# A two-layer decoder step on one core: boundaries with three units, column-tiled square sums and no GpSimd

## The chip, the cores and the metric

The kernel runs on one core of a Trainium2 chip. The metric is the device time of one execution in microseconds. The engines are named as the profile names them: PE (TensorE), DVE (VectorE), ACT (ScalarE), POOL (GpSimd), SP (SyncE, which here only issues DMAs).

## The reference

A trunk of two layers over 512 prompt rows and 8 x 4 sample rows (T = 544 rows together, width 1024). Each layer is a mixer and then a ConvFFN, each with a norm before and a norm after it:

```python
def rms_norm(x, g):
    x32 = x.astype(jnp.float32)
    y = x32 * lax.rsqrt(jnp.mean(x32 * x32, axis=-1, keepdims=True) + EPS) * g.astype(jnp.float32)
    return y.astype(x.dtype)
...
def conv_ffn(xn, prev, w_up, conv_w, w_down):
    a, b = jnp.split(xn @ w_up, 2, axis=-1)
    a, new_prev = causal_dwconv(a, prev, conv_w)
    return (jax.nn.gelu(a) * b) @ w_down, new_prev
...
    for l in range(DEPTH):
        h = rms_norm(x, p['norm_mix_pre'][l])
        ...
        x = x + rms_norm(mix, p['norm_mix_post'][l])
        h = rms_norm(x, p['norm_ffn_pre'][l])
        fo, fs = conv_ffn(h, ffn_prev[l], p['w_ffn_up'][l], p['ffn_conv_w'][l], p['w_ffn_down'][l])
        x = x + rms_norm(fo, p['norm_ffn_post'][l])
```

Layer 0's mixer is a gated short convolution beside a sliding-window attention. Layer 1's is a gated linear recurrence (HGRN2) with eight heads. So the program has eight matrix phases: in_ab, out_ab, up0, down0, in_c, out_c, up1, down1, and norms between them.

## The kernel before

Everything is held transposed: x is `[128, 8, 544]`, eight tiles of 128 features by 544 rows. A **unit** is one output tile of 128 features of a phase. Its weights (128 x 1024) come by one DMA from the SP queue into one of four `raw` buffers, and are then split into a high and a low part: ACT casts (`w_hi`, L696), DVE subtracts (`w_lo`, L1039), one half unit at a time. A half is four weight tiles. The split weights lie in two slots, and unit n uses slot n % 2. Each product takes three passes of PE (`h_hi` by `w_hi`, `h_lo` by `w_hi`, `h_hi` by `w_lo`) on two column blocks of 272, so a half is 24 matmuls and a unit is 48 (`half`, L365). A unit is accumulated in one of two accumulators (`acc`, two PSUM banks each). The other four banks are `A`, for everything else.

The order on every engine is written out by hand. Each engine has its own program, and semaphores join them. `half_done` counts finished halves, `hi_ready` and `lo_ready` count split halves, `evac` counts accumulators that DVE has read.

A **boundary** lies between two phases, ahead of in_ab, up0, in_c and up1 (the first has no norm after it). It goes like this:

- `stats` (L410): PE sums the squares of the last output over the features with a matrix of ones. ACT makes the reciprocal root (`norm_root`, L708 and L710).
- `boundary`: for each of the eight tiles k, `mix` is scaled by the root (L1235 on DVE for even k, L1541 on POOL for odd k), x is updated (L1240, DVE), ACT writes `h_hi` (L716) and the square of x into one of two scratch buffers (L724), POOL adds that square to a running sum (L1557, L1547), DVE writes `h_lo` (L1047). A POOL sum that is late holds ACT's next square, and so its next `h_hi`.
- `keep_warm`: PE runs 14 matmuls on ones, whose result nobody reads (L373).
- `first_pair`: PE takes the tiles k as they come, for the first two units of the next phase together (96 matmuls), and then runs `stats` for the new norm. Nothing is normalised ahead of the product: the first two units are copied out raw (L1076), and are multiplied by the new root, `rstd`, once it is there (L1261 in up, L1401 in in_c). Later units are multiplied as they are read.
- Units 2 and 3 follow on PE, while DVE, ACT and POOL go through the first unit's chain: convolution, gelu, product with the gate (L1261 to L1268 in up), or the decays of the first head (L1401 to L1494 in in_c). The splits of the halves 8 and 9, which are unit 4's weights, stand behind that chain on ACT and on DVE.

In in_c, `hgrn_tick` puts the recurrence between the halves. In its tick 6 of the first head PE runs `keep_warm(20)` and then the transposes of `kd` (L632) and of the values (L638).

Of the kernel before, what the change touches and what calls it, by code (L numbers as in the profile page):

```python
# [36 lines left out]
P = 128  # L37
# [32 lines left out]
RESCALED = {"in_ab": 0, "up0": 2, "in_c": 4, "up1": 6}  # L70

# [24 lines left out]
HALF = (KFH + 1) // 2 * P  # L96

# [43 lines left out]
def build(nc, dram):  # L141
# [11 lines left out]
    with ctx:  # L153
# [16 lines left out]
        w_hi = [sb(f"w_hi{i}", [P, KFH * P], F32R) for i in range(2)]  # L170
        w_lo = [sb(f"w_lo{i}", [P, KFH * P], F32R) for i in range(2)]
# [5 lines left out]
        with ExitStack() as at:  # L177
            mix = sb("mix", [P, KD, T], F32, at)
            over = sb("mix_rest", [P, KD, T], F32, at)

            with ExitStack() as a:
# [46 lines left out]
        acc = [ctx.enter_context(nc.psum_tensor(f"acc{i}", [P, 2, 512], F32)) for i in range(2)]  # L228
        A = [bank(f"aux{i}") for i in range(4)]
# [5 lines left out]
        half_done = sem("half_done")  # L235

# [20 lines left out]
        mix_scaled = sem("mix_scaled")  # L257
        stat_done = sem("stat_done")
        rstd_ready = sem("rstd_ready")
        rescaled = sem("rescaled")  # L260
        sp_ready = sem("sp_ready")
        tap_ready = sem("tap_ready")
# [49 lines left out]
        def _(sp_q):  # L312
# [10 lines left out]
            for name, units, kt_ in PHASES:  # L323
# [16 lines left out]
                with sp_q.Fori(0, units // 4) as i:  # L340
                    for u in range(4):
                        unit(name, u, i)
            for k in range(KD):
                sp_q.wait_ge(x_new, 3 * KD + k + 1)
                sp_q.dma_start(dram["o_x"][:, k, :], x[:, k, :]).then_inc(x_out, 16)
            sp_q.wait_ge(x_out, 16 * KD)


        @block.tensor
        def _(pe):  # L350
            def half(m, off, out, moving, kt_base, start, stop, tile_waits=None, ks=None, signal=1):

                n, half_, _, kts = half_of(m + off if isinstance(off, int) else m)
                slot = n % 2
                if ks is None or 0 in ks:
                    pe.wait_ge(lo_ready, m + 1 + off)
                for k in ks or range(kts):
                    cols = slice(half_ * HALF + k * P, half_ * HALF + (k + 1) * P)
# [8 lines left out]
                if signal:  # L367
                    mm.then_inc(half_done, signal)

            def keep_warm(n):  # L370

                for _ in range(n):
                    pe.matmul(A[3][:, 0:P], ones[:], ones[:], start=True, stop=True)  # L373
# [14 lines left out]
            def first_pair(name, norm):  # L388
# [5 lines left out]
                for k in range(8):  # L394
                    e = k // 4
                    for u in range(2):

                        half(m + 2 * u + e, 0, u, h, 4 * e, e == 0, e == 1, tile_ready(norm // 2) if u == 0 else None,
                             ks=[k % 4], signal={(0, 3): 1, (0, 7): 1, (1, 7): 2}.get((u, k), 0))
                stats(norm)  # L400

            def stats(norm):

                for src, ready, count in ((S[2], sq_added, KD - 1), (S[1], sq_ready, KD)):
                    for t in range(2):
                        if src is S[1] and t == 0 and norm % 2:
                            pe.wait_ge(sq_cols, (norm + 1) // 2)
                        else:
                            pe.wait_ge(ready, count * (norm + 1))
                        mm = pe.matmul(A[t][:, 0:H], ones[:], src[:, t * H:(t + 1) * H], start=src is S[2],  # L410
# [90 lines left out]
            first_pair("in_ab", 0)  # L501
            pe.wait_ge(const_in, 48)
            for u in range(2, 18):
                pe.wait_ge(evac, u - 1)
                for e in range(2):
                    m = 2 * u + e
                    half(m, 0, u % 2, h, 4 * e, e == 0, e == 1)
                    for f in extra.get(m, []):
# [19 lines left out]
            def ffn(layer):  # L528
# [3 lines left out]
                def up(i, units):  # L532
                    for u in units:
                        pe.wait_ge(evac, TILE0[name] + u - 1 + 4 * i)
                        for e in range(2):
                            half(2 * (UNIT0[name] + u) + e, 8 * i, u % 2, h, 4 * e, e == 0, e == 1)

                first_pair(name, norm)
                up(0, (2, 3))
# [1247 lines left out]
```

## Time and profile before

| what | value |
|---|---|
| median of 3 runs (lowest, highest) | 1488.95 us (1488.82, 1490.62) |
| span of the profiled execution | 1489.4 us |
| PE, PEld busy | 1409.5 us (95%), 1373.8 us (92%) |
| DVE, ACT, POOL busy | 868.8 us (58%), 557.0 us (37%), 318.5 us (21%) |
| mean granted clock of TensorE | 0.968 |
| chain that ended last | PE 76%, DVE 15%, issue 4%, ACT 3% |

A row of a timeline is the start and the length in us, the engine, the line, the operation, what it writes and reads with its shape, how many like it in a row, and in brackets how long the engine was idle before it and who released it. Matmuls are pipelined: the next one starts before the last has ended, so the distance of two starts is what counts. Matmuls on plain fp32 (those with `ones`) leave two records each. The profile gives no time around the span of that execution, and its span is 0.45 us over the median of the runs.

### The profile page before, as it was taken

How to read it: one execution, taken by the hardware profiler on the slowest of the kernel's cores; microseconds unless marked ns; L12 is line 12 of the kernel's file. 1: busy time of each engine (PE TensorE's matmuls, PEld its weight loads, DVE VectorE, ACT ScalarE, POOL GpSimd, SP SyncE). 2: the span in 40 equal slices, each digit the busy share in tenths (PEclk: the TensorE clock that was granted, in tenths of full speed). 3: DMA queues.
4: the chain of work that ended last, by engine and by line, in shares of the span. 5: the costliest groups of instructions: out<-in, count | busy, mean ns of one | idle time of the engine just before them, and what ended most of it. 6: DMA issues, size and time to landing. Idle time of an engine off the chain costs nothing.

```text
span 1489.4 us, 27801 instructions
## 1 busy us (share of the span) xinstructions
PE 1409.5 (95%) x10712; PEld 1373.8 (92%) x10712; DVE 868.8 (58%) x1319; ACT 557.0 (37%) x1022; POOL 318.5 (21%) x405
## 2 busy tenths in 40 slices
PE   8899998999999999978999999989799999999995
PEld 8887897999999999978999988889799999999995
DVE  6356538665656522278777878864766556553224
ACT  5234334433333322235444444433443333332221
POOL 2123224111111100143222222221511111111002
PEclk9989998999999999999999999989899999999998
DMA  7311121322222322221222222222122232233211
GB/s 261 90 44 55 58 86 39 89 84 87 95 85 84 117 97 79 76 70 57 73 86 86 73 70 75 70 73 87 44 75 95 87 96 85 84 111 110 78 39 60
DMA packets 38527, 123.33 MB, mean 83 GB/s; under 512 B 4104, under 2 KB 9864, under 8 KB 38344
## 3 DMA queue, kind: packets, MB, share of 16 engines
q1 hardware_dynamic: 31888, 110.74, 23.3%
q10 hardware_dynamic: 6408, 11.38, 2.0%
q8 instruction: 39, 0.64, 0.2%
q0 software_dynamic: 176, 0.44, 0.1%
q14 instruction: 16, 0.13, 0.0%
HBM read 113.98 MB, written 8.57 MB: 82 GB/s over the span
## 4 chain that ended last, share of the span: by engine, by line
PE 76%; DVE 15%; issue 4%; ACT 3%; ACTq 1%; DMA 0%; DVEq 0%; POOL 0%; SPq 0%
PE acc L365 68%; PE aux L577 2%; DVE w_lo L1039 2%; DVE x L1240 2%; PE aux L614 1%; DVE lev L1337 1%; DVE mix L1235 1%; PE acc L383 1%; DVE v_s L1492 1%; DVE scratch L1443 1%; DVE h_lo L1047 1%; DVE lev L1331 1%; PE aux L488 1%; DVE c_E L1494 1%; PE aux L468 1%
## 5 line engine op out<-in xcount | busy, mean ns | idle before, releaser
L1039 DVE TENSOR_TENSOR w_lo<-raw,w_hi 128x512 fp32r<-128x512 f32 (+1 forms) x372 | 320.6, 864 | 400.9 <-ACT w_hi L696 400.1
L365 PE MATMUL acc<-h_hi,w_hi 128*128 128x272 f32 x2208 | 477.4, 298 | 27.7 <-DVE h_lo L1047 22.9
L365 PE MATMUL acc<-h_hi,w_lo 128*128 128x272 f32 x2208 | 465.9, 293 | 0.0
L365 PE MATMUL acc<-h_lo,w_hi 128*128 128x272 f32 x2208 | 465.4, 293 | 0.0
L696 ACT CAST w_hi<-raw 128x512 fp32r<-128x512 f32 (+1 forms) x372 | 238.4, 643 | 425.4 <-PE acc L365 412.0
L365 PEld LDWEIGHTS acc<-h_hi,w_hi 128*128 128x128 f32 x2208 | 356.0, 193 | 37.7 <-issue 17.2
L365 PEld LDWEIGHTS acc<-h_lo,w_hi 128*128 128x128 f32 x2208 | 356.8, 194 | 0.0
L365 PEld LDWEIGHTS acc<-h_hi,w_lo 128*128 128x128 f32 x2208 | 354.7, 194 | 0.0
L365 PE MATMUL acc<-g_hi,w_lo 128*128 128x272 f32 x684 | 141.6, 288 | 0.0
L365 PE MATMUL acc<-g_hi,w_hi 128*128 128x272 f32 x684 | 141.4, 288 | 0.0
L365 PE MATMUL acc<-g_lo,w_hi 128*128 128x272 f32 x684 | 141.0, 288 | 0.0
L365 PEld LDWEIGHTS acc<-g_hi,w_hi 128*128 128x128 f32 x684 | 107.6, 188 | 0.0
L365 PEld LDWEIGHTS acc<-g_lo,w_hi 128*128 128x128 f32 x684 | 107.5, 189 | 0.0
L365 PEld LDWEIGHTS acc<-g_hi,w_lo 128*128 128x128 f32 x684 | 106.7, 189 | 0.0
L1547 POOL TENSOR_TENSOR scratch<-scratch 128x544 f32<-128x544 f32 x40 | 60.0, 1499 | 211.6 <-ACT scratch L829 195.7
L1634 POOL TENSOR_TENSOR scratch<-scratch,rstd 128x544 f32<-128x544 f32 x44 | 60.0, 1363 | 169.1 <-ACT scratch L887 169.1
L887 ACT ACTIVATE scratch<-scratch 128x544 f32<-128x544 f32 x44 | 29.0, 659 | 112.2 <-DVE scratch L1060 112.2
L893 ACT CAST g_hi<-scratch 128x544 f32 (+1 forms) x44 | 28.5, 647 | 98.0 <-DVE scratch L1290 93.7
L1575 POOL COPY sp<-st_f 128x16 f32 (+1 forms) x44 | 8.8, 200 | 256.1 <-DVE scratch L1284 243.0
L883 ACT ACTIVATE scratch<-scratch,vec 128x544 f32<-128x544 f32 x44 | 33.0, 751 | 65.7 <-DVE scratch L1284 64.0
L1292 DVE TENSOR_TENSOR g_lo<-scratch,g_hi 128x544 f32 (+1 forms) x42 | 30.5, 726 | 38.3 <-ACT g_hi L893 38.3
L365 PE MATMUL acc<-y_hi,w_hi 128*128 128x272 f32 x240 | 51.1, 294 | 1.7 <-DVE y_lo L1448 1.6
(244 smaller groups left out, 1669.4 us busy)
## 6 DMA issues: line engine op xcount, KB each, us to landing
raw<-in_w_up SPq DMA_DIRECT2D x88, 512.0 KB, 3.5
raw<-in_w_down SPq DMA_DIRECT2D x32, 704.0 KB, 4.0
raw<-in_w_in_c SPq DMA_DIRECT2D x32, 512.0 KB, 3.5
raw<-in_w_in_ab SPq DMA_DIRECT2D x18, 512.0 KB, 3.6
raw<-in_w_out_ab SPq DMA_DIRECT2D x8, 512.0 KB, 3.6
S<-in_state ACTq DMA_DIRECT2D x8, 512.0 KB, 4.2
o_ss<-Snew ACTq DMA_DIRECT2D x8, 512.0 KB, 2.6
raw<-in_w_out_c SPq DMA_DIRECT2D x8, 512.0 KB, 3.5
```

The lines of the kernel that those rows point to most:

```text
L365: mm = pe.matmul(acc[out][:, t, 0:H], w[slot][:, cols], mv[:, kk_, t * H:(t + 1) * H], start=start and k == 0 and q == 0, stop=stop and k ...
L383: mm = pe.matmul(acc[1][:, t, 0:H], w[n % 2][:, cols], mv[:, kt_base + k, t * H:(t + 1) * H], start=False, stop=k == kts - 1 and q == 2)
L577: mm = pe.matmul(out, lhs[:, cs], moving, start=True, stop=True)
L696: act.copy(w_hi[n % 2][:, h_ * HALF:h_ * HALF + kts * P], raw[n % 4][:, cols]).then_inc(hi_ready, 1)
L883: act.activation(S[1][:], S[0][:], ACT.Copy, scale=vec[:, bass.ds(w + u + 2 * i, 1)]).then_inc(tap_ready, 1)
L887: act.activation(S[2][:], S[1][:], ACT.Gelu_apprx_tanh).then_inc(act_done, 1)
L893: act.copy(g_hi[:, u + 2 * i, :], S[3][:]).then_inc(g_hi_ready, 1)
L1039: dve.tensor_tensor(w_lo[n % 2][:, to], raw[n % 4][:, cols], w_hi[n % 2][:, to], ALU.subtract).then_inc(lo_ready, 1)
L1240: dve.scalar_tensor_tensor(x[:, k, :], mix[:, k, :], col(pg, k), x[:, k, :], ALU.mult, ALU.add).then_inc(x_new, 1)
L1292: dve.tensor_tensor(g_lo[:, j, :], S[3][:], g_hi[:, j, :], ALU.subtract).then_inc(g_ready, 1)
L1547: pool.tensor_tensor(S[2][:], S[2][:], S[e][:], ALU.add).then_inc(sq_added, 1)
L1634: pool.tensor_tensor(S[2][:], S[2][:], rstd[:], ALU.mult).then_inc(gate_ready, 1)
```

## The change

- The first group of a phase has three units. The third has weight slots of its own (`w_hi2`, `w_lo2`; `slot_of`). The splits of units 1 and 2 of the next phase are moved ahead of the end of the phase before (`group_splits`). PE takes unit 2 first for the last tile.
- Squares of x go to a buffer of their own, `sq`, for all eight tiles. PE sums them in `square_sums`: each product with 32 columns of ones goes to one of four column tiles, four squares after tile 5 and four in tile 7. ACT and DVE copy the sums from PSUM (`sums_out`, `first_pair`), and two more matmuls add up the partitions (`pre_stats`), between the halves of unit 3.
- POOL does no work in boundaries: no scaling of `mix`, no sums of squares ahead of a phase. DVE scales all eight tiles. POOL still sums the squares of the phases' outputs.
- The four spare banks are now accumulators 2 and 3, of which `A` is a view. Up uses four accumulators in turn (`UP_ACC`). `keep_warm` writes into accumulator 2.
- The outputs of the convolution states are issued by SP, ahead of `o_x`, and no longer by POOL.

```diff
+GROUPS = ("in_ab", "up0", "in_c", "up1")
+UP_ACC = (0, 3, 2, 1)
+def slot_of(n, fixed=True):
+
+    for name in GROUPS:
+        if fixed and n - UNIT0[name] == 1:
+            return 2
+        if fixed and n - UNIT0[name] == 2:
+            return (n + 1) % 2
+    return n % 2
...
-            return {0: (), 1: (5, 6), 2: ()}.get(t, (t + 4,)) if first else (t + 4,)
+            return {0: (), 1: (6, 7), 2: (), 3: ()}.get(t, (t + 4,)) if first else (t + 4,)
...
-            def first_pair(name, norm):
+            def first_group(name, norm):
 
                 m = 2 * UNIT0[name]
                 if TILE0[name]:
                     keep_warm(14)
                     pe.wait_ge(evac, TILE0[name])
                 for k in range(8):
+                    d = k // 4
+                    for u in ((0, 1, 2) if k < 7 else (2, 0, 1)):
+
+                        half(m + 2 * u + d, 0, u, h, 4 * d, d == 0, d == 1, tile_ready(norm // 2), ks=[k % 4],
+                             signal={(0, 3): 1, (0, 7): 1, (1, 7): 4}.get((u, k), 0), also=third_done if (u, k) == (2, 7) else None)
+                        if (u, k) == (2, 5):
+                            square_sums(norm, 0)
+                        if (u, k) == (2, 7):
+                            square_sums(norm, 1)
+            def square_sums(norm, d):
+
+                if d == 0 and norm:
+                    pe.wait_ge(rstd_ready, 2 * norm)
+                for j in range(4):
+                    pe.wait_ge(sq_ready, KD * norm + 4 * d + j + 1)
+                    for t in range(2):
+                        mm = pe.matmul(A[2 + t][32 * j:32 * j + 32, 0:H], ones[:, 0:32], sq[:, 4 * d + j, t * H:(t + 1) * H],
+                                       start=d == 0, stop=d == 1)
+                if d:
+                    mm.then_inc(sq_summed, 1)
+
+            def pre_stats(norm):
+
+                for t in range(2):
+                    pe.wait_ge(sums_taken, norm + 1 + t)
+                    pe.matmul(A[2 + t][:, 0:H], ones[:], S[2][:, t * H:(t + 1) * H], start=True, stop=True
+                              ).then_inc(stat_done, 1)
...
+                first_group(name, norm)
+                pe.wait_ge(evac, TILE0[name] + 2)
+                for e in range(2):
+                    half(2 * (UNIT0[name] + 3) + e, 0, 1, h, 4 * e, e == 0, e == 1)
+                    if e == 0:
+                        pre_stats(norm)
+                pe.wait_ge(rstd_ready, 2 * (norm + 1))
+                with pe.Fori(1, KF // 2) as i:
+                    for u in range(4):
+                        pe.wait_ge(evac, TILE0[name] + u - 3 + 4 * i)
                         for e in range(2):
+                            half(2 * (UNIT0[name] + u) + e, 8 * i, UP_ACC[u], h, 4 * e, e == 0, e == 1)
...
                         if prev is None:
+                            pe.wait_ge(rstd_ready, 10)
+                            pe.wait_ge(evac, tile("in_c", 2))
                             keep_warm(20)
                         pe.wait_ge(C["kd_ready"], cur + 1)
...
-                    if name == "in_ab" and k < 2:
+                    if name == "in_ab" and k < 3:
                         split(2 * k, 0)
                         split(2 * k + 1, 0)
-                    if k == (7 if name == "in_ab" else 6):
-                        split(2 * UNIT0[name] + 4, 0)
-                    buffer_free(2 * pre, k)
-                    act.activation(S[k % 2][:], x[:, k, :], ACT.Square).then_inc(sq_ready, 1)
+                    act.activation(sq[:, k, :], x[:, k, :], ACT.Square).then_inc(sq_ready, 1)
...
+            def first_pair(name, norm, outs):
 
                 m = 2 * UNIT0[name]
+                split(m + 6, 0)
+                dve.wait_ge(sq_summed, norm // 2 + 1)
+                dve.wait_ge(sums_taken, norm + 1)
+                dve.tensor_copy(S[2][:, H:T], A[3][:, 0:H]).then_inc(sums_taken, 1)
                 for u, out in enumerate(outs):
-                    dve.wait_ge(half_done, m + 2 * u + 2)
+                    dve.wait_ge(half_done, m + (2, 6)[u])
                     dve.tensor_copy(tok2(out), acc_v[u]).then_inc(evac, 1)
-                for q in halves_at(1, True):
-                    split(m + q, 0)
+                split(m + 7, 0)
                 dve.wait_ge(evac, TILE0[name] + 2)
...
                 for k in range(KD):
-                    if k % 2 == 0:
-                        step.mark(dve.tensor_tensor(mix[:, k, :], mix[:, k, :], S[3][:], ALU.mult))
-                    else:
-                        dve.wait_ge(mix_scaled, KD // 2 * (pre - 1) + 1 + k // 2)
-                    lo(k - 2)
+                    step.mark(dve.tensor_tensor(mix[:, k, :], mix[:, k, :], S[3][:], ALU.mult))
+                    if k == 2 and pre < 4:
+                        split(2 * UNIT0[name] + 5, 0)
+                    lo(k - 1)
```

**DVE at the first unit of up0.** The rows run from the copy of the first two units out of PSUM to the splits of unit 4 (`w_lo` is one split half, `scratch<-scratch,rstd` the first unit's product with the root, `g_lo` the end of its chain). Before:

```order
L1076 COPY scratch<-acc 128x544 x2
L1039 TENSOR_TENSOR w_lo<-raw,w_hi 128x512 x2
L1261 TENSOR_TENSOR scratch<-scratch,rstd 128x544
L1056 SCALAR_TENSOR_TENSOR scratch<-scratch,vec 128x511
L1057 SCALAR_TENSOR_TENSOR scratch<-sp,vec,scratch 128x32
L1059 SCALAR_TENSOR_TENSOR scratch<-scratch,vec 128x510
L1060 SCALAR_TENSOR_TENSOR scratch<-sp,vec,scratch 128x32
L1039 TENSOR_TENSOR w_lo<-raw,w_hi 128x512
L1266 TENSOR_TENSOR scratch<-scratch 128x544
L1268 TENSOR_TENSOR g_lo<-scratch,g_hi 128x544
L1039 TENSOR_TENSOR w_lo<-raw,w_hi 128x512 x2
```

and in the changed kernel:

```order
L1128 TENSOR_TENSOR w_lo<-raw,w_hi 128x512
L1165 COPY scratch<-acc 128x272
L1168 COPY scratch<-acc 128x544 x2
L1128 TENSOR_TENSOR w_lo<-raw,w_hi 128x512
L1353 TENSOR_TENSOR scratch<-scratch,rstd 128x544
L1145 SCALAR_TENSOR_TENSOR scratch<-scratch,vec 128x511
L1146 SCALAR_TENSOR_TENSOR scratch<-sp,vec,scratch 128x32
L1148 SCALAR_TENSOR_TENSOR scratch<-scratch,vec 128x510
L1149 SCALAR_TENSOR_TENSOR scratch<-sp,vec,scratch 128x32
L1357 TENSOR_TENSOR scratch<-scratch 128x544
L1359 TENSOR_TENSOR g_lo<-scratch,g_hi 128x544
L1128 TENSOR_TENSOR w_lo<-raw,w_hi 128x512 x2
```

The split inside the chain (half 7) has moved ahead of the product with `rstd`. The last row, the halves 8 and 9 of unit 4, stands where it stood: behind `g_lo`.

**PE at tick 6 of the first head of in_c.** The rows run from the last matmuls of unit 3's first half to the transposes (`c_kd` are the decayed keys, `c_vv` the values, `ones` the matrix of ones). Before:

```order
L365 MATMUL acc<-h_hi,w_lo 128x272 x2
L373 MATMUL aux<-ones 128x128 x20
L632 MATMUL aux<-ident,c_kd 128x128 [waits kd_ready]
L632 MATMUL aux<-ident,c_kd 128x128 x3
L633 MATMUL aux<-ident,c_kd 32x128
L638 MATMUL aux<-ident,c_vv 128x128 [waits kdT_copied,evac]
```

and in the changed kernel:

```order
L391 MATMUL acc<-h_hi,w_lo 128x272 x2
L449 MATMUL acc<-scratch,ones 128x272 [waits sums_taken] x2
L401 MATMUL acc<-ones 128x128 [waits evac,rstd_ready]
L401 MATMUL acc<-ones 128x128 x19
L689 MATMUL acc<-ident,c_kd 128x128 [waits kd_ready]
L689 MATMUL acc<-ident,c_kd 128x128 x3
```

The twenty matmuls on ones now have a wait in front of them: for the root and for the reading of the values' accumulator (unit 2), into which they write.

## Rows read from the trace of the kernel before

**Rows 1.** Chain in order of time: start us, us, what (up0 and down0)
```profile
277.26 363.31 PE acc L365 x2898
```

**Rows 2.** Timeline of PE around the boundary ahead of up0
```profile
228.34 3.29 PE L373 MATMUL aux<-ones 128*128 128x128 f32 x28
235.71 0.79 PE L365 MATMUL acc<-h_hi,w_hi 128*128 128x272 f32 x2 [4.08 <-DVE h_lo L1047]
236.31 0.66 PE L365 MATMUL acc<-h_lo,w_hi 128*128 128x272 f32 x2
236.76 0.65 PE L365 MATMUL acc<-h_hi,w_lo 128*128 128x272 f32 x2
...
256.45 2.00 PE L410 MATMUL aux<-scratch,ones 128*128 128x272 f32 x8
258.08 0.61 PE L365 MATMUL acc<-h_hi,w_hi 128*128 128x272 f32 x2
...
277.26 0.51 PE L365 MATMUL acc<-h_hi,w_hi 128*128 128x272 f32 x2 [0.79 <-DVE scratch L1290]
```

**Rows 3.** Timeline of DVE, the same boundary
```profile
229.97 0.72 DVE L1235 TENSOR_TENSOR mix<-mix,scratch 128x544 f32<-128x544 f32 x1 [1.12 <-ACT scratch L710]
230.73 3.51 DVE L1240 SCALAR_TENSOR_TENSOR x<-mix,vec,x 128x544 f32<-128x544 f32 x2
...
251.43 0.77 DVE L1240 SCALAR_TENSOR_TENSOR x<-mix,vec,x 128x544 f32<-128x544 f32 x1
252.13 0.77 DVE L1047 SCALAR_TENSOR_TENSOR h_lo<-x,vec,h_hi 128x544 fp32r<-128x544 f32 x1
253.34 1.37 DVE L1047 SCALAR_TENSOR_TENSOR h_lo<-x,vec,h_hi 128x544 fp32r<-128x544 f32 x1 [0.44 <-ACT h_hi L716]
```

**Rows 4.** Timeline of POOL and of ACT, the same boundary and behind it
```profile
230.01 3.65 POOL L1541 TENSOR_TENSOR mix<-mix,scratch 128x544 f32<-128x544 f32 x2 [6.42 <-ACT scratch L710]
...
232.50 0.75 ACT L716 ACTIVATE h_hi<-x,vec 128x544 fp32r<-128x544 f32 x1 [2.57 <-DVE x L1240]
...
267.33 1.14 ACT L696 CAST w_hi<-raw 128x512 fp32r<-128x512 f32 x2
```

**Rows 5.** Windows of 1 us, PE: us, busy (records), granted clock, DMA share, GB/s
```profile
235.00:236.00 1.00, 0.29 (x1) 0.50 0.00 0
...
240.00:241.00 1.00, 1.00 (x6) 0.50 0.00 0
241.00:242.00 1.00, 0.49 (x3) 0.71 0.00 0
```

**Rows 6.** Timeline of DVE after the first pair of up0
```profile
259.92 0.73 DVE L1261 TENSOR_TENSOR scratch<-scratch,rstd 128x544 f32<-128x544 f32 x1 [1.34 <-ACT rstd L710]
...
268.10 1.29 DVE L1039 TENSOR_TENSOR w_lo<-raw,w_hi 128x512 fp32r<-128x512 f32 x2
```

**Rows 7.** Timeline of PE in in_ab: eight products in four column tiles, and what follows
```profile
54.41 0.66 PE L441 MATMUL aux<-kc,qbd 128*32 128x132 f32 x16
55.00 0.52 PE L365 MATMUL acc<-h_hi,w_hi 128*128 128x272 f32 x2
```

**Rows 8.** Timeline of PE and of DVE in the first head of in_c
```profile
684.88 4.62 PE L373 MATMUL aux<-ones 128*128 128x128 f32 x40
689.34 0.60 PE L632 MATMUL aux<-ident,c_kd 128*128 128x128 f32 x4
694.00 1.09 PE L638 MATMUL aux<-ident,c_vv 128*128 128x128 f32 x4 [3.96 <-DVE kt_s L1367]
...
691.11 0.71 DVE L1405 TENSOR_TENSOR c_vv<-acc,rstd 128x544 f32<-128x544 f32 x1
```

**Rows 9.** Start: timeline of PE, and the third unit's weights from issue to landing
```profile
10.64 0.82 PE L365 MATMUL acc<-h_hi,w_hi 128*128 128x272 f32 x2 [2.89 <-DVE w_lo L1039]
...
L319 SPq DMA_DIRECT2D raw<-in_w_in_ab x1: 498/498/498, 5.9 to 5.9; - x1
...
DMA to landing us min/median/max: 7.9/7.9/7.9
```

**Rows 10.** Timeline at the end, DVE
```profile
1474.12 0.73 DVE L1235 TENSOR_TENSOR mix<-mix,scratch 128x544 f32<-128x544 f32 x1 [2.75 <-ACT scratch L710]
...
1485.43 1.48 DVE L1240 SCALAR_TENSOR_TENSOR x<-mix,vec,x 128x544 f32<-128x544 f32 x2
```

More of the change, by code:

```diff
@@ L342, in _ @@
                         unit(name, u, i)
+            sp_q.wait_ge(sp_ready, CA + 2 * KF)
+            sp_q.wait_ge(tails_out, CA + 2 * KF)
+            for out, state in (("o_ca", tail_a), ("o_cs", st_a), ("o_fp", tail_f), ("o_fs", st_f)):
+                sp_q.dma_start(dram[out], state[:]).then_inc(conv_states_out, 16)
             for k in range(KD):
@@ L346, in _, with half @@
             sp_q.wait_ge(x_out, 16 * KD)
+            sp_q.wait_ge(conv_states_out, 16 * 4)
         @block.tensor
         def _(pe):
-            def half(m, off, out, moving, kt_base, start, stop, tile_waits=None, ks=None, signal=1):
+            def half(m, off, out, moving, kt_base, start, stop, tile_waits=None, ks=None, signal=1, also=None):
                 n, half_, _, kts = half_of(m + off if isinstance(off, int) else m)
-                slot = n % 2
+                slot = slot_of(n, isinstance(off, int))
                 if ks is None or 0 in ks:
@@ L368, in half @@
                     mm.then_inc(half_done, signal)
+                if also is not None:
+                    mm.then_inc(also, 1)
             def keep_warm(n):
                 for _ in range(n):
-                    pe.matmul(A[3][:, 0:P], ones[:], ones[:], start=True, stop=True)
+                    pe.matmul(A[1][:, 0:P], ones[:], ones[:], start=True, stop=True)
             def last_half(m, moving, kt_base):
@@ L405, in stats @@
                     for t in range(2):
-                        if src is S[1] and t == 0 and norm % 2:
-                            pe.wait_ge(sq_cols, (norm + 1) // 2)
-                        else:
-                            pe.wait_ge(ready, count * (norm + 1))
-                        mm = pe.matmul(A[t][:, 0:H], ones[:], src[:, t * H:(t + 1) * H], start=src is S[2],
+                        if src is S[1] and t == 0:
+                            pe.wait_ge(sq_cols, done + 1)
+                        else:
+                            pe.wait_ge(ready, count)
@@ L411, in stats @@
+                        mm = pe.matmul(A[2 + t][:, 0:H], ones[:], src[:, t * H:(t + 1) * H], start=src is S[2],
                                        stop=src is S[1])
@@ L500, in _ @@
             keep_warm(12)
[L501 to L504, printed above, removed]
+            first_group("in_ab", 0)
+            for u in range(3, 18):
+                pe.wait_ge(evac, 2 if u < 5 else u - 1)
                 for e in range(2):
@@ L652, in head @@
                         half(2 * (UNIT0["in_c"] + u) + e, 8 * hd, u % 2, h, 4 * e, e == 0, e == 1)
+                        if prev is None and e == 0:
+                            pre_stats(4)
                         hgrn_tick(2 * u + e, prev, hd)
[L655 to L656 removed]
+            first_group("in_c", 4)
+            head(0, None, (3,))
             with pe.Fori(1, HEADS) as hd:
@@ L906, in down @@
                         for t in range(4):
+                            if last and t == 2 and layer == 0:
+                                group_splits(2 * UNIT0["in_c"])
                             if last and t == 3:
                                 last_out(3 + 4 * layer)
-                            split(2 * UNIT0[name] + 4 * e + t + 4 + s_off, 8 * i if s_off == 0 else 0)
+                                if layer == 0:
+                                    split(2 * UNIT0["in_c"] + 5, 0)
+                            elif not last or t < 2:
+                                split(2 * UNIT0[name] + 4 * e + t + 4 + s_off, 8 * i if s_off == 0 else 0)
                         if not last:
@@ L1308, in down @@
                         for t in range(4):
-                            if t == 3 and e == 1 and s_off > 0:
+                            last = e == 1 and s_off > 0
+                            if last and t == 3 and layer == 0:
+                                group_splits(2 * UNIT0["in_c"])
+                            if t == 3 and last:
                                 last_out(2 * UNIT0[name] + 8 + s_off, 2 + 2 * layer)
```

197 lines of the change are left out of this document (94 added, 103 removed).

## Prediction

> **What bounds the kernel now.** I read the page's shares first, then the chain in order of time, then the timelines of one boundary on each engine. PE is busy 95% of the span. In up and down one piece of the chain holds 2898 matmuls in 363.31 us, 0.1254 us each, with nothing between them [rows 1]: there PE alone sets the time, and only fewer matmuls would help. What can be won lies in the boundaries. The last matmuls on ones begin at 228.34 and take 3.29 us, the first pair begins at 235.71, 4.08 us of idle time later, and is done at 256.45 [rows 2]: 96 matmuls worth 12.0 us took 20.7.
>
> The boundary's own chain starts when DVE scales the first tile, at 229.97 [rows 3]. Two causes stretch it. Where POOL works beside it, an update of x takes 1.75 us (3.51 for two) against 0.77 where POOL is idle [rows 3, 4]. And the clock falls: PE idles, the granted clock is then 0.50 [rows 5], which is 1.2 GHz, and two matmuls start 0.45 us apart instead of 0.25 [rows 2], until 241.5: 5.8 us after PE came back.
>
> The last thing to see lies behind the boundary. The root is there at 259.92, the first unit's chain follows, and only behind it, at 268.10, DVE splits unit 4's weights, 1.29 us for two halves [rows 6]. PE has units 2 and 3 to do in that time, from 258.08 to 270.1, and then unit 4 to 276.1. It loses 0.79 us once, ahead of unit 5 [rows 2], because DVE has not yet read unit 3's accumulator.
>
> **The boundary with POOL out of it.** From the rows without POOL: x takes 0.77, ACT's `h_hi` 0.75 behind it, `h_lo` starts then and holds DVE 0.70 before the next x [rows 3, 4]. That is 2.30 us per tile, plus one split (0.65). The first `h_lo` ends at 233.1 instead of 235.7, the last at 249.5 instead of 254.7. Three units need 18 matmuls per tile, 2.26 us at full clock: PE just keeps pace. It idles 1.5 us instead of 4.1, so I take the clock to stay high.
>
> **Column-tiled sums.** No row has 272 columns in column tiles. Sixteen records of 132 columns in column tiles of 32 run from 54.41 to 55.00, 0.59 us [rows 7]. Four plain products of 272 columns take 1.63 us from 256.45 to 258.08 [rows 2], at most 0.41 to 0.46 each. Wholly concurrent and scaled by columns, `square_sums` takes 0.59 x 272/132 = 1.2 us; one after another, 8 x 0.45 = 3.6. I take 1.2, the row's own rate, and keep 0.9 and 3.6 as bounds.
>
> The Trainium skill ("TensorE: Matmul & The Clock Gate", Measured speedup vs the span model) states 2.38 times for three column tiles; by that it would be 1.5 us, and the whole 2 to 3 us slower than my sum. No run here shows that case. It also says there, under The mechanism, that matmuls start strictly in program order; the code's order puts both column blocks of one tile behind each other, against this change.
>
> **Up0, step by step.** Tiles 0 to 5 are done at 247.2, sums 248.4, tile 6 at 250.7, unit 2's part of tile 7 at 251.4, sums 252.6, units 0 and 1 at 254.1. So 144 matmuls are done at 254.1; before, that stood at 264.1 (258.08 + 6.02). Ten microseconds of PE work have moved ahead. But the root does not come earlier. Behind the sums stand a copy on ACT and one on DVE (0.5 each), the reading of two accumulators (1.4; unit 3 starts at 255.0), three microseconds of unit 3, `pre_stats` (0.92, two of the products above) and the rest of the root's 1.84 (258.08 to 259.92 [rows 2, 6]): it comes at 260.4, 0.5 later than before. The chain of the first unit loses the split in its middle and saves 0.4. Unit 4's first half is split at 268.8, as it was.
>
> PE, though, has only unit 3 left and is done with it at 262.0. **It stands idle for 6.8 us ahead of unit 4**, where it used to work. Four accumulators don't help, since weights are what is missing. Idle so long, it falls to half clock again; 3.4 to 5.8 us of that cost 1.7 to 2.9, I take 2.2. Unit 5 then begins at 268.8 + 6.0 + 2.2 = 277.0, against 277.26: **-0.3 us**. The same in up1, **-0.3**. Bounds: -2.5 with a clock that stays high, +4 with one that falls in the group as well.
>
> **In_c.** The same boundary, 417.6 us later. The root comes 0.5 to 0.8 later, and the values are read by 692.1 (before, from 691.11 [rows 8]). Now comes the new wait: the twenty matmuls on ones ran from 684.88 in time that was idle; now they may start only at 692.1. At full clock they take 4.46 us (684.88 to 689.34 [rows 8]); behind 15 us of idle time they begin at half, 6.9. So the transposes of the keys begin at 699.1 instead of 689.34. ACT and DVE wait for them in order: the values' transposes, 694.00 before, begin at 701.2. What follows on PE ran partly at half clock before and won't now, but DVE's queue (differences, states) moves with it by 7. I take **+6.5**; +9 if the clock stays low, +3 if it never fell and DVE catches up.
>
> **The start.** PE was never short of work here after 10.64 [rows 9], so moved work wins nothing. The third unit's weights are issued at 5.9 and land 7.9 us later, at 13.8 [rows 9]; a cast (0.6 [rows 4]) and a subtraction (0.65 [rows 6]) later, PE can go on at 15.2, having done 12 matmuls of tile 0 by 12.0. ACT's later tiles are queued behind that cast. The 132 others take 20 at half clock (4.6 us) and 112 at full (14.0), with sums 2.4: 36.2. Then 0.9 of waiting, unit 3 with `pre_stats` (6.9), and the splits behind the root: unit 4 begins at 44.8. Before it was 24.6 + 1.6 + 12.0 = 38.2. **+6.5**; bounds +3.5 (weights early, full clock) and +9.
>
> **The end.** DVE had 1474.12 to 1486.9 [rows 10]. Alone, eight pairs of 0.76 + 0.70 make 11.7: **-1.0**. The state outputs on SP stand ahead of outputs that aren't ready for hundreds of microseconds: nothing; if SP were late, each would cost under 1 us.
>
> **Sum.** 6.5 - 0.3 + 6.5 - 0.3 - 1.0 = +11.4 on the execution's span of 1489.4: 1500.8. The span is 0.45 over the median, so 1500.4.
>
> **Rivals.**
> - *Faster: PE's work was the bound and the moved work counts.* Unit 4's weights would have to be split before 262.0, so that PE never waits for the chain. Then each up boundary wins 264.1 - 254.1 less 0.9 and 0.9, some 8 us, in_c nothing: 1489 + 12 - 16 = 1485 with my other losses, 1473 without them. For it: PE is 95% busy and the chain names it for 76%. Against it: the order of DVE, which splits unit 4 behind `g_lo`. It decides at 6.8 us of idle time: any less of it is gain. Chance 0.16.
> - *The sums run in program order, or one after another.* Then each boundary's root is late by 3.5 to 4.8, four times: +14 to +19, 1514 to 1520. For it: two column blocks per tile in a row. Against it: [rows 7]. Chance 0.12.
> - *Nothing, within 3 us.* The third slot, the free POOL and the fewer stalls each change what they should, but losses at the start and in in_c are half of mine and the up boundaries give 3 each: 1489. Chance 0.12.
> - *The four accumulators do nothing*, since the only wait on them is 0.79 us. I hold this to be so in every case.
>
> **How the numbers follow.** My own case has 0.60 and spans 1493 to 1510 by its bounds. The range reaches to the case without effect below and to the start of the late sums above: 1486 to 1515, with some 0.2 left out. Under 0.2% (3 us) a measurement of this kernel can't tell from no change. Faster 0.16, same 0.12, slower 0.72.
>
> **What would show it.** In the changed trace: x and `h_lo` at 0.77 in all boundaries; `h_hi` every 2.3 us; the first group of up0 done some 2 us before 256.4 with 144 matmuls; a gap of 5 to 8 us on PE ahead of unit 4, ended by a `w_lo`, and half clock behind it; in in_c twenty matmuls on ones behind the reading of the values, and 10 us and more without PE ahead of them; at the start unit 4 at 44 to 46. I am wrong if PE has no gap ahead of unit 4, or if the sums take over 2 us each.

## The result, and the profile after

| what | before | after |
|---|---|---|
| median (lowest, highest) | 1489.2 us (1488.82, 1490.62), 4 runs | 1504.23 us (1502.6, 1504.78), 4 runs |
| ratio, with its 95% interval | | 1.0095 (1.0083 to 1.0106) |
| span of the profiled execution | 1489.4 us | 1502.8 us |
| PE, DVE, ACT, POOL busy | 1409.5, 868.8, 557.0, 318.5 us | 1408.8, 843.2, 557.2, 247.6 us |

The change costs 15.0 us, about 1%. The forecast was 1500.4, in a range of 1486 to 1515. PE is as busy as before and POOL does 71 us less; neither tells where the time went. From the page of the changed kernel, the busy times and the chain:

```profile
PE 1408.8 (94%) x10824; PEld 1368.0 (91%) x10824; DVE 843.2 (56%) x1339; ACT 557.2 (37%) x1026; POOL 247.6 (16%) x361
...
PE 79%; DVE 12%; issue 3%; ACT 3%; ACTq 1%; DMA 0%; SPq 0%; POOL 0%; DVEq 0%; POOLq 0%
```

The chain has 3% less of DVE and 3% more of PE: inside the boundaries DVE's slow updates of x are gone, as meant.

To find the stages, take one landmark that every version has: the first matmul of `last_half`, which ends each output phase (in the changed kernel it stands at 230.30, 646.81, 1063.66 and 1481.43 us). The distances between them are the stages, each read from one profiled execution:

| stage | before | after | difference | predicted |
|---|---|---|---|---|
| start, to out_ab's last half | 223.48 | 230.30 | +6.8 | +6.5 |
| up0 and down0, with their boundary | 416.93 | 416.51 | -0.4 | -0.3 |
| in_c and out_c | 409.73 | 416.85 | +7.1 | +6.5 |
| up1 and down1 | 416.80 | 417.77 | +1.0 | -0.3 |
| end | 22.46 | 21.37 | -1.1 | -1.0 |

How far is one such number to be trusted? The runs further below tell. Where their edits leave up0 alone, up0 took 416.5 to 418.0 us, and where they leave in_c alone, in_c took 415.2 to 417.9. A difference of up to 1.5 us in up0 and 2.7 in in_c can thus be chance.

**Up0.** The chain of waits of the changed kernel in order of time, from the root of out_ab's norm on (start, length, what):

```profile
236.78 0.73 DVE mix L1330
...
237.54 0.80 DVE x L1335
...
238.36 0.76 ACT h_hi L785
...
239.14 0.80 DVE h_lo L1136
...
240.08 2.50 PE acc L391 x18
...
242.61 11.75 PE acc L391 x90
254.36 1.07 PE acc L440 x16
255.44 3.22 PE acc L391 x24
258.66 1.07 PE acc L440 x16
259.73 1.72 PE acc L391 x12
...
272.20 1.34 POOL scratch L1708
...
274.99 0.73 DVE g_lo L1359
275.72 0.61 DVE w_lo L1128
...
276.38 23.70 PE acc L391 x177
```

Compare with [rows 2, 3]. DVE, ACT, DVE take 0.8 us each and hand over at once. Ninety matmuls follow in 11.75 us, 0.13 each, and the granted clock is 1.00 from the first tile on. The group of 144 matmuls and both sums are done at 261.4. Then the chain leaves PE: at 276.38 PE comes back, and what let it go is a `w_lo`. PE's own timeline there, first in up0, then in up1 (the bracket is PE's idle time and who ended it):

```profile
276.38 0.82 PE L391 MATMUL acc<-h_hi,w_hi 128*128 128x272 f32 x2 [6.91 <-DVE w_lo L1128]
277.00 0.66 PE L391 MATMUL acc<-h_lo,w_hi 128*128 128x272 f32 x2
...
278.81 0.60 PE L391 MATMUL acc<-h_hi,w_lo 128*128 128x272 f32 x2
279.25 0.41 PE L391 MATMUL acc<-h_hi,w_hi 128*128 128x272 f32 x2
...
1109.67 0.82 PE L391 MATMUL acc<-h_hi,w_hi 128*128 128x272 f32 x2 [6.91 <-DVE w_lo L1128]
1110.29 0.66 PE L391 MATMUL acc<-h_lo,w_hi 128*128 128x272 f32 x2
...
1115.28 0.50 PE L391 MATMUL acc<-h_hi,w_hi 128*128 128x272 f32 x2
1115.62 0.41 PE L391 MATMUL acc<-h_lo,w_hi 128*128 128x272 f32 x2
```

A pair that takes 0.66 us runs at 1.2 GHz, one of 0.41 at 2.4. Behind the same idle time of 6.91 us the half clock lasts 2.9 us in up0 and 5.6 in up1. Half of that is lost: 1.4 and 2.8. This is the difference between -0.4 and +1.0 in the table. It isn't bound to the place: in the run e_warm_bank below, which doesn't touch up, the half clock behind the same 6.91 us lasted 6.2 us in up0, and up0 took 1.5 us more.

**In_c.** PE at tick 6 of the first head (L401 is `keep_warm`):

```profile
700.42 7.31 PE L401 MATMUL acc<-ones 128*128 128x128 f32 x40 [15.45 <-DVE c_vv L1503]
707.56 0.60 PE L689 MATMUL acc<-ident,c_kd 128*128 128x128 f32 x4
...
709.88 0.63 PE L695 MATMUL acc<-ident,c_vv 128*128 128x128 f32 x4 [1.62 <-DVE kt_s L1464]
```

Against [rows 8], less the 6.4 us by which this boundary came late: the transposes of the keys begin at 701.2, not 689.34, those of the values at 703.5, not 694.00. A smaller loss lies ahead of it. The granted clock fell to 0.50 in this boundary's group, for 3.4 us from 658 on, and the group took 23.2 us from its first matmul (657.58) to unit 3 (680.77), where it took 22.2 in up0, and 22.2 in in_c of the runs e_warm_bank and e_split_four.

**The start.** The chain, up to unit 4 at 44.68, with the landing of the third unit's weights first:

```profile
5.72 7.04 DMA raw<-in_w_in_ab
12.79 0.63 ACT w_hi L763
13.44 0.70 DVE w_lo L1128
14.18 14.81 PE acc L391 x96
29.00 1.07 PE acc L440 x16
...
44.68 15.26 PE acc L391 x120
```

The third unit's weights arrive at 12.76, are split, and only then does PE go on. **The end** runs as worked out, an update of x every 1.45 us up to 1500.3:

```profile
1488.60 0.72 DVE L1330 TENSOR_TENSOR mix<-mix,scratch 128x544 f32<-128x544 f32 x1 [2.75 <-ACT scratch L779]
1489.36 0.79 DVE L1335 SCALAR_TENSOR_TENSOR x<-mix,vec,x 128x544 f32<-128x544 f32 x1
...
1499.54 0.79 DVE L1335 SCALAR_TENSOR_TENSOR x<-mix,vec,x 128x544 f32<-128x544 f32 x1
```

### The profile page after: what moved, and what is told of

It reads as the page before. It is cut to its first block, busy times and chain, and to the rows that moved or that the text cites. A ratio compares the mean times of both kernels' runs of the same rounds, so it can differ in the third digit from the quotient of the medians.

```text
span 1502.8 us, 27983 instructions
## 1 busy us (share of the span) xinstructions
PE 1408.8 (94%) x10824; PEld 1368.0 (91%) x10824; DVE 843.2 (56%) x1339; ACT 557.2 (37%) x1026; POOL 247.6 (16%) x361
## 4 chain that ended last, share of the span: by engine, by line
PE 79%; DVE 12%; issue 3%; ACT 3%; ACTq 1%; DMA 0%; SPq 0%; POOL 0%; DVEq 0%; POOLq 0%
PE acc L391 70%; PE acc L632 2%; DVE w_lo L1128 2%; DVE lev L1434 1%; PE acc L669 1%; DVE v_s L1590 1%; PE acc L411 1%; DVE scratch L1541 1%; DVE lev L1428 1%; PE acc L440 1%; DVE c_E L1592 1%; PE acc L539 1%; DVE x L1335 1%; PE acc L519 1%; PE acc L401 0%
## 5 line engine op out<-in xcount | busy, mean ns | idle before, releaser
L391 PEld LDWEIGHTS acc<-h_hi,w_hi 128*128 128x128 f32 x2208 | 352.4, 192 | 39.9 <-DVE w_lo L1128 21.7
L391 PEld LDWEIGHTS acc<-h_lo,w_hi 128*128 128x128 f32 x2208 | 352.6, 191 | 0.0
L391 PEld LDWEIGHTS acc<-h_hi,w_lo 128*128 128x128 f32 x2208 | 350.8, 192 | 0.0
L1644 POOL TENSOR_TENSOR scratch<-scratch 128x544 f32<-128x544 f32 x20 | 27.1, 1356 | 196.3 <-ACT scratch L901 196.3
```

The source lines that it names most:

```text
L391: mm = pe.matmul(acc[out][:, t, 0:H], w[slot][:, cols], mv[:, kk_, t * H:(t + 1) * H], start=start and k == 0 and q == 0, stop=stop and k ...
L1644: pool.tensor_tensor(S[2][:], S[2][:], S[k % 2][:], ALU.add).then_inc(sq_added, 1)
```

## Experiments

Each is the changed kernel with one edit. My theory after the comparison was that three things cost the time: the splits of unit 4 behind the first unit's chain (both up), the matmuls on ones behind the reading of the values (in_c), and the third unit in the start. The rival for all of them was that something behind each wait is late anyway, so that mending it gives little.

### In_c: the matmuls on ones

```diff
                         if prev is None:
                             pe.wait_ge(rstd_ready, 10)
+                            keep_warm(20, 3)
                             pe.wait_ge(evac, tile("in_c", 2))
-                            keep_warm(20)
```

> The changed kernel with in_c's twenty matmuls on ones written into the first half of accumulator 3 and moved ahead of the wait for the values. Theory (the only new wait of in_c is that these matmuls stand behind the reading of the values, because both lie in accumulator 2): they run at about 688, in time that is idle anyway, the transposes of the keys begin at about 700.5 instead of 707.6, out_c's last half comes 7 us earlier, and the whole is 6 to 7 us faster than the changed kernel's 1504.2: 1497.5. Rival (DVE's queue is late by itself, and the transposes wait for it): the transposes move by 7, but what follows on DVE does not, and the whole wins under 2 us: 1502 to 1504.

> The changed kernel without in_c's twenty matmuls on ones (their results are never read). Theory (they only cost time where they now stand): as the run that moves them ahead, 6 to 7 us faster than 1504.2, so 1497.5; the transposes run at half clock for some 5 us more, which costs under 1 us. Rival (the clock that they bring back is worth their time): 1502 to 1504, and the run that moves them to the idle time is 4 us or more faster than this one.

The first (e_warm_bank) came to 1499.6 us, the second (e_warm_none), with `keep_warm(20)` taken out, to 1499.53. The stage in_c fell from 416.85 to 411.96 and 410.21; before the change it was 409.73. So this wait is nearly the whole loss in in_c, and the rival (under 2 us) falls. The medians are 4.6 to 4.7 faster, not 6 to 7. In the first the stage itself gained less than I thought, 4.9. In the second it gained 6.6, of which the median shows 4.7; executions of one kernel lie up to 4 us apart (1497.29 to 1501.3 for the first), so the two can't be told apart. Whether the clock is worth keeping for this stretch was not tested. The first run didn't keep it: its matmuls on ones ran from 687.00 to 691.7, PE then stood idle for 9.22 us, and the granted clock was 0.50 at the transposes (windows of 1 us from 701 on), as in the run without any:

```profile
700.95 1.11 PE L689 MATMUL acc<-ident,c_kd 128*128 128x128 f32 x4 [9.22 <-DVE c_vv L1503]
```

The transposes of the keys still waited for the values in both. In the run without ones:

```profile
700.37 1.08 PE L688 MATMUL acc<-ident,c_kd 128*128 128x128 f32 x4 [15.41 <-DVE c_vv L1502]
```

They go to accumulator 2, in which the values lie, so DVE must have read them. It reads them at 699.56, behind the scan, the keys' decay, three level operations (`lev`) and one split, though it had 0.7 us free at 691.5. The next edit puts the reading there:

```diff
                     dve.tensor_scalar(S[1][:], S[1][:], F_FLOOR, None, ALU.max).then_inc(C["ff_ready"], 1)
+                    if prev is None:
+                        head_out(5, cur)
```

> The kernel without in_c's twenty matmuls on ones (1499.5), with DVE's reading of the values moved from behind two splits and two level steps to the 0.7 us in which it waits for ACT's logarithm. Theory (the transposes of the keys waited for the values at 700.4, while the keys themselves were ready at 696.5): they begin at 696.6, in_c is 3 to 4 us shorter, 1496. Rival (the half clock behind the idle time and DVE's queue take it back): within 1.5 us of 1499.5.

Measured (e_values): 1497.38, 2.2 less. The first transposes now wait for the keys alone; the second ones had moved less:

```profile
695.99 1.09 PE L688 MATMUL acc<-ident,c_kd 128*128 128x128 f32 x4 [11.67 <-POOL c_kd L1729]
...
701.18 1.09 PE L694 MATMUL acc<-ident,c_vv 128*128 128x128 f32 x4 [3.90 <-DVE kt_s L1463]
```

This boundary came 0.6 us earlier in that execution. Less that, the first moved by 3.8 us and the second by 1.5 (from 703.28), since `kt_s` stands in DVE's own queue. At PE's next product of this head (L701, `vt,kt`) the lead was 2.4 us. The stage as a whole went from 410.21 to 409.92, 0.3 only. But on the same product of the later heads, whose code is the same in both runs, this run lies between 0.8 us ahead and 1.1 behind, so one stage time can't tell whether the lead was kept. By the median neither number was met: 2.2 is less than the theory's 3 to 4 and more than the rival's 1.5. That DVE's queue took part of the 3.8 back is shown for the second transposes; for the rest it stays open.

### Up: the splits of units 4 to 6

The first edit moves the splits of the halves 8 to 11. On DVE (ACT has the casts at the places that match):

```diff
                 split(m + 7, 0)
+                if name[:2] == "up":
+                    split(m + 8, 0)
+                    split(m + 9, 0)
                 dve.wait_ge(evac, TILE0[name] + 2)
...
                         dve.tensor_tensor(S[0][:], S[0][:], rstd[:], ALU.mult).then_inc(rescaled, 1)
+                        split(2 * UNIT0[name] + 10, 0)
...
                                 conv(S[0], col(w, j), col(w + KF, j), pair, pair)
+                                if first and u == 0:
+                                    split(2 * UNIT0[name] + 11, 0)
```

> The changed kernel with the splits of units 4 and 5 of up0 and up1 (four halves on ACT and DVE) moved ahead of and between the steps of the first unit's chain. Theory (PE stood idle 6.9 us ahead of unit 4 because its weights were split behind g_lo, and the clock fell over it): no gap ahead of unit 4, unit 5 at about 276 instead of 284 in up0, at most 1 us of waits behind it; each up is 6.5 to 8.5 us shorter, the whole 13 to 17 faster than 1504.2: 1489. Rival (the boundary is bound by the chain of the first units on ACT and DVE, which the moved splits only reorder): the wait moves to unit 6 or later, where DVE is behind, and each up wins under 3 us: 1498 to 1504.

Measured (e_split_four): 1498.96, 5.3 less. Up0 is 2.2 us shorter, up1 2.1. The theory's 1489 was missed by 10 us. The wait ahead of units 4 and 5 is gone, and a new one stands ahead of unit 6. From the chain:

```profile
283.83 1.28 ACT L982
285.13 0.63 ACT w_hi L764
285.78 0.70 DVE w_lo L1133
```

and PE's timeline:

```profile
286.52 0.82 PE L392 MATMUL acc<-h_hi,w_hi 128*128 128x272 f32 x2 [4.70 <-DVE w_lo L1133]
```

L982 loads ACT's table for gelu. The rival had both the place and the time right (1498 to 1504, each up under 3 us). But was that wait one of the chain, or again one of order? The second edit also splits unit 6 inside the second pair's chain (halves 12 and 13). Not shown are the casts on ACT, and the second round of the loop, which is written out on both engines with its own places for the splits:

```diff
                                 dve.tensor_tensor(tok2(S[0][:]), acc_v[UP_ACC[2 * u]], tok2(rstd[:]), ALU.mult
                                                   ).then_inc(evac, 1)
+                                if first:
+                                    split(2 * UNIT0[name] + 12, 0)
...
                                 conv(S[0], col(w, j), col(w + KF, j), pair, pair)
+                                if first:
+                                    split(2 * UNIT0[name] + 11 + 2 * u, 0)
```

> The kernel with four halves split early (1499.0, whose wait had moved to unit 6: 4.7 us, weights again, behind the second pair's chain and a table load on ACT), with unit 6's two halves also split inside that chain. Theory (every wait of the first units is one for weights whose split is queued behind the chain): unit 6 begins without a wait over 1 us, no half clock behind it, each up another 5 to 6 us shorter: 1488 to 1490. Rival (PE then waits for accumulators that the chain of pairs has not read, whose pace is some 8 us per pair against 12 of PE): a wait ahead of unit 7 or 8 of 2 us or more, the whole 1493 or more.

Measured: 1489.23 (ten runs), 15.0 less than the change. Up0 takes 409.68 and up1 409.61, 7 us less than before the change. What is left:

```profile
291.79 0.52 PE L392 MATMUL acc<-h_hi,w_hi 128*128 128x272 f32 x2 [1.17 <-DVE w_lo L1138]
```

So the theory holds: what the change moved ahead is worth 7 us in each up, and it was lost because six halves of weights were split too late, not because the chain is too slow. How the 7 us divide between the third unit, the free GpSimd and the column tiles is not shown: no run undoes the third unit alone. Nor were the early splits tried on the kernel before, whose one wait behind the boundary is 0.79 us [rows 2].

### The four accumulators

```diff
-                        pe.wait_ge(evac, TILE0[name] + u - 3 + 4 * i)
+                        pe.wait_ge(evac, TILE0[name] + u - 1 + 4 * i)
                         for e in range(2):
-                            half(2 * (UNIT0[name] + u) + e, 8 * i, UP_ACC[u], h, 4 * e, e == 0, e == 1)
+                            half(2 * (UNIT0[name] + u) + e, 8 * i, u % 2, h, 4 * e, e == 0, e == 1)
```

> The changed kernel with up's loop back on accumulators 0 and 1 in turn, behind the old wait for the reading of the unit before last. Theory (the four accumulators do nothing in this kernel, because ahead of unit 4 weights are missing and after that PE never waits): the same as the changed kernel, 1504.2 within 2 us, at most 0.8 us more per up ahead of unit 5. Rival (they are what keeps up without waits): over 1506.

> The kernel with four halves split early (1499.0) with up's loop on accumulators 0 and 1. Theory (once weights are early, the next thing that is missing is the accumulator of unit 3, which DVE reads at about 284): unit 5 waits for it, some 5 us, but unit 6 had a wait of 4.7 us for weights that now lies behind this one, so the whole is the same within 2 us: 1497 to 1501. Rival (the waits add): 1505 and more.

Alone, 1505.25, 1.0 more than the change, with ranges that overlap (1504.01 to 1508.02 against 1502.6 to 1504.78). Its trace shows 8.23 us without PE ahead of unit 4 in place of 6.91, in both up, and it is no longer a `w_lo` that ends them:

```profile
277.48 0.82 PE L391 MATMUL acc<-h_hi,w_hi 128*128 128x272 f32 x2 [8.23 <-DVE scratch L1375]
```

Where weights are early, 1504.81, 5.9 us more than with four accumulators (4.0 in up0 and 2.3 in up1 by the stages). Unit 4 then waits until DVE has read unit 2 (L1384), which it starts to do at 275.98:

```profile
276.84 0.81 PE L392 MATMUL acc<-h_hi,w_hi 128*128 128x272 f32 x2 [7.42 <-DVE scratch L1384]
```

My theory for the second was wrong in place and size. I took the wait for one ahead of unit 5, on unit 3's accumulator. It is unit 4 that waits, for unit 2 to be read, and this read also stands behind the chain. The rival's number (1505 and more) was all but met. But the edit itself brings this wait. Unit 2 lies in accumulator 2 and unit 4 goes to accumulator 0, which was read long before; the old condition on `evac` asks for unit 2 all the same. So the runs price the old wait and the two accumulators together: 1.3 us more of idle time per up as the change stands, and 3 us per up as soon as weights are there in time. What the accumulators alone are worth is not shown. Without it unit 5 would, by the order of the reads, wait for unit 3.

### The start

```diff
+                if norm == 0:
+                    order = [(u, k) for k in range(8) for u in range(2)] + [(2, k) for k in range(8)]
...
-                if k < 3:
-                    split(2 * k, 0)
-                    split(2 * k + 1, 0)
+                if k in (0, 1, 6):
+                    split(2 * min(k, 2), 0)
+                    split(2 * min(k, 2) + 1, 0)
```

> The changed kernel with the start rebuilt: units 0 and 1 over all eight tiles, the sums of squares behind them, then unit 2 by itself, whose splits stand behind tile 6; the first statistics in the middle of unit 2. Theory (the start lost 6.4 us because the third unit's splits and matmuls stood between the tiles while the clock was low and its weights landed late): unit 4 at 39 instead of 44.7, the whole 4.5 to 6 us faster: 1499. Rival (the x tiles and the square activations on ACT set the pace, whatever the units' order): unit 4 within 1.5 us of 44.7, the whole 1503 to 1504.

Measured: 1498.73, 5.5 less; out_ab's last half is 5.7 us earlier. Its chain:

```profile
10.50 13.10 PE acc L393 x90
23.59 2.01 PE acc L453 x32
25.60 3.20 PE acc L393 x24
28.80 0.92 PE acc L463 x4
```

From 10.50 on PE runs through both units and the sums without a wait. The pace of the tiles was not the bound; the third unit was.

### GpSimd and the column tiles

Two parts that I held to be gains were undone, one at a time. First, GpSimd again scales the odd tiles of `mix`, behind its sums:

```diff
+                pool.wait_ge(rstd_ready, 2 * norm + 2)
+                for k in range(1, KD, 2):
+                    pool.tensor_tensor(mix[:, k, :], mix[:, k, :], S[3][:], ALU.mult).then_inc(mix_scaled, 1)
```

> The changed kernel with one part undone: GpSimd again scales the odd tiles of mix in all four boundaries, back to back from the root on. Theory (beside GpSimd an update of x on DVE takes 1.75 us where it takes 0.78 alone, and the pace of the tiles sets when PE can run the first group): the first two to four updates of x take 1.7 us, the first group begins 1 to 2 us later and idles more, the clock falls in it: 2 to 4 us in each of three boundaries and 1 at the end, 1510 to 1516. Rival (DVE's own multiplications that GpSimd takes over are worth as much as what it slows): 1504 within 2 us.

DVE then takes the odd tiles as GpSimd finishes them instead of scaling them. Measured: 1518.04 (1514.99 to 1521.54), 13.8 more. DVE in up0's boundary:

```profile
238.91 1.74 DVE L1339 SCALAR_TENSOR_TENSOR x<-mix,vec,x 128x544 f32<-128x544 f32 x1
...
242.34 1.86 DVE L1339 SCALAR_TENSOR_TENSOR x<-mix,vec,x 128x544 f32<-128x544 f32 x1
244.13 1.87 DVE L1334 TENSOR_TENSOR mix<-mix,scratch 128x544 f32<-128x544 f32 x1
...
247.22 0.77 DVE L1339 SCALAR_TENSOR_TENSOR x<-mix,vec,x 128x544 f32<-128x544 f32 x1
```

GpSimd works from 238.19 to 245.4. Beside it two updates of x and one scaling take 1.7 to 1.9 us each, though an `h_lo` at 241.53 takes only 0.89; behind it an update of x takes 0.77. The clock falls in this group, too: 0.63 is granted on average from 242 to 246. Up0, in_c and up1 are 5.0, 5.4 and 2.6 us longer, the start and the end 1.4 and 1.1: the mechanism is the one expected, its price is higher in two boundaries than the 2 to 4 us that I gave it.

Second, the sums of squares as plain products over all 128 columns:

```diff
-                    mm = pe.matmul(A[2 + t][32 * j:32 * j + 32, 0:H], ones[:, 0:32], sq[:, 4 * d + j, t * H:(t + 1) * H],
-                                   start=d == 0, stop=d == 1)
+                    mm = pe.matmul(A[2 + t][:, 0:H], ones[:], sq[:, 4 * d + j, t * H:(t + 1) * H],
+                                   start=d + j == 0, stop=d + j == 4)
```

> The changed kernel with the square sums of its four groups as plain matmuls over all 128 columns, one after another (eight of 272 columns per half of the tiles, 0.45 us each by the plain rows, so 3.6 us where column tiles took 1.14), and the statistics' scale made to fit. Theory (without column tiles the sums lie on PE's path, both blocks of each group): each block 2.4 us longer, each group 3.5 to 4.8 later, four groups, 1518 to 1523. Rival (the first block hides in the pace of the tiles, and only the second counts): 1512 to 1515.

Measured: 1523.14, 18.9 more, just past the upper edge of what was expected, 4.1 to 5.6 in each of the four stages. First the change's block in up0, then this kernel's:

```profile
254.29 1.14 PE L440 MATMUL acc<-sq,ones 128*32 128x272 f32 x16
```

```profile
258.76 3.83 PE L440 MATMUL acc<-sq,ones 128*128 128x272 f32 x16
262.23 0.61 PE L391 MATMUL acc<-h_hi,w_hi 128*128 128x272 f32 x2
```

A block holds PE for 3.47 us (258.76 to 262.23) instead of 1.07. Neither is hidden: PE just keeps pace with the tiles.

### All repairs together

> All repairs together: the start in two steps (1498.7 alone), six halves split early in both up (1489.2), no matmuls on ones in in_c (1499.5) and the early reading of the values. Theory (the losses lie in different stages and add): 1504.2 - 5.5 - 15.0 - 4.7 - 3.5 = 1475.5, between 1473 and 1479, faster than both kernels. Rival (what one stage gains another gives back, since the profiles of the single repairs showed each stage's own waits): over 1482.

Measured: 1475.64 (1474.39 to 1476.14), 13.6 us faster than the kernel before, ratio 0.9904 (0.9887 to 0.992), and 28.6 faster than the change. The single repairs, 5.5, 15.0 and 6.9, add to 27.4. Its stages are 222.31, 409.67, 410.69 and 409.59. Against the kernel before that is -1.2, -7.3, +1.0, -7.2, so the gain lies in the start and in up. Whether in_c still loses is open: the same code in in_c took 409.92 in e_values, and 1.0 us is less than this stage varies by.

## Why the prediction was right, and where not

**The boundary** came as worked out, once 6.8 us are taken off for the late start. The first `h_lo` was done at 233.1 (forecast 233.1), the tiles came 2.30 us apart (2.30), PE idled 1.62 (1.5) and its clock stayed high in up0, the group was done at 254.6 (254.1), the root there at 261.0 (260.4). In in_c the clock did not stay high, see below.

**Column tiles.** The forecast of 1.2 us was met by 1.14. By an estimate from the Trainium skill ("TensorE: Matmul & The Clock Gate", Measured speedup vs the span model), which has 2.38 times for three tiles, it would have been 1.5; here four tiles gained 3.47 / 1.07 = 3.2 times. The worry that two column blocks in a row run one after another did not come true.

**Ahead of unit 4.** Forecast 6.8 us of idle time, ended by a `w_lo`; measured 6.91 in both up. For the half clock behind it I took 2.2 us; it was 1.4 in up0 and 2.8 in up1. So up0 came out at -0.4 (-0.3), and up1 at +1.0 (-0.3). The term of up1 lies inside the bounds given; it is off by the clock (0.6) and by unit 4, which began 0.8 late in both up (269.6 in up0, less the 6.8 us, against 268.8). The term of up0 was met in part by luck: there the half clock cost 0.8 less than I took, which hid the 0.8. With the 6.2 us of half clock that e_warm_bank had there, up0 came to +1.1.

**In_c.** Forecast +6.5, measured +7.1. The keys' transposes were put at 699.1 and came at 701.2. DVE had read the values by 693.9 (700.27 less the 6.4), where I had 692.1, and from the first matmul on ones to the transposes 7.1 us passed, not 6.9. The 1.8 us arose in the group: 1.0 is the half clock at 658, where I had taken the clock to stay high, 0.4 is what up0's group was late by too, and 0.3 came with the first tile.

**The start** was put at 44.8 for unit 4 and came at 44.68, though the weights landed 7.0 us after their issue and not 7.9. PE went on at 14.2 (15.2), but at half clock for 5.6 us (4.6). **The end**: -1.0 against -1.1.

**The sum** was +11.4 on the span, the trace shows +13.4. Two steps were off. The terms fell short by 2.0 us together, 1.3 of them in up1 and 0.6 in in_c. And the last step failed: I set the span 0.45 us over the median and took that off. Every run listed since has 1.8 us around its span (1504.57 us with a span of 1502.8, for one; the kernel before, 1489.11 with 1487.3). A span of 1489.4 thus belongs to an execution of some 1491.2 us, 2.0 over the median of the table, while the changed kernel's profile (1504.57) lies 0.3 over its own. The shown profile was a long execution of the kernel before; that makes up the 1.6 us by which the medians (+15.0) differ more than the traces (+13.4).

**The rivals.** The faster one named the right mechanism and its condition, unit 4's weights split before PE runs out. The run with six halves early is that case: 7 us per up, where I had written some 8. The late sums were real as a price (four times 4.1 to 5.6) but not in this kernel. "The four accumulators do nothing" nearly holds for this change (1.3 us of idle time per up), and not "in every case", as I put it: with the weights early, two accumulators behind the old wait cost 3 us per up.

## What to carry to other kernels

Work that is moved ahead of a wait is worth nothing until what follows is moved ahead as well: look up what the engine will need next, who prepares it, and what stands before that in the preparer's queue. One buffer more shows little effect as long as something else is missing, so judge it only when that is mended. A stage read from one profile can be off by 1 to 3 us, so check a small difference against stages that the edit left alone. And a profile's span should be compared with that same execution's time, not with a median.

## What was not expected of the hardware

- The same idle time of 6.91 us was followed by 2.9 us at half clock in one place and 5.6 in another, in one execution, and by 6.2 in e_warm_bank at the first of the two places. The cost of such a stall is known to about 1.6 us only.
- In in_c the run without matmuls on ones was as fast as the one that had them in the idle time (1499.53 and 1499.6). They ended 9.22 us before the work, and the granted clock was 0.50 again when it began.
- Four column tiles of 32 ran plain fp32 products of 272 columns 3.2 times as fast as full-width ones after one another (1.07 and 3.47 us for eight).
